# Convolution weights first, two supers' convolutions in the first step, key turns and weight requests moved

**Trace summary.** One profiled execution on the slowest core, in us unless ns is written; L12 is line 12 of the kernel. 1 busy time (PEld: TensorE's weight loads), 2 busy tenths in 40 slices (PEclk: granted clock), 3 DMA queues, 4 the chain that ended last, 5 costly groups with the idle time before them and its releaser, 6 DMA issues.

```text
span 1795.6 us, 27782 instructions; the slowest of 8 cores (1782.1 to 1795.6 us)
## 1 busy us (share of the span) xinstructions
PE 1622.6 (90%) x10088; PEld 933.9 (52%) x10212; DVE 906.5 (50%) x1444; ACT 753.8 (42%) x1697; POOL 479.1 (27%) x420
## 2 busy tenths in 40 slices
PE   3888899989799999999988879998969999999995
PEld 2666666654344544544466656666424445445442
DVE  1477667765242212217767766776624422122458
ACT  2454455553333243343255665555423332432431
POOL 3233233330100010007863432223201100100266
PEclk8999999999899999999989999999989999999998
DMA  9823412286823006036523230114594130320012
GB/s 148 196 39 49 93 42 48 54 147 87 169 68 71 24 27 115 13 61 115 101 53 60 48 50 18 25 24 83 89 183 99 38 75 22 73 60 13 16 79 105
DMA packets 96609, 129.22 MB, mean 72 GB/s; under 512 B 57696, under 2 KB 62176, under 8 KB 96480
## 3 DMA queue, kind: packets, MB, share of 16 engines
q0 software_dynamic: 26816, 74.46, 25.0%
q1 hardware_dynamic: 69664, 52.99, 11.0%
HBM read 143.81 MB, written 31.33 MB: 98 GB/s over the span
## 4 chain that ended last, share of the span: by engine, by line
PE 66%; ACT 8%; DMA 7%; POOL 7%; DVE 7%; issue 6%; ACTq 0%; DVEq 0%; POOLq 0%; SPq 0%
PE ps L584 25%; PE ps L612 22%; PE ps L348 8%; PE ps L492 7%; DMA arena<-xb 4%; DMA arena<-w_in 2%; POOL arena L1193 2%; POOL arena L1213 2%; POOL arena L1188 2%; PE ps L412 1%; DMA arena<-sh 1%; DVE arena L1103 1%; PE ps L414 1%; ACT arena L779 1%; POOL arena L1204 1%
## 5 line engine op out<-in xcount | busy, mean ns | idle before, releaser
L584 PE MATMUL ps<-arena 128*128 128x512 bf16 (+1 forms) x2560 | 486.2, 350 | 30.2 <-DMA arena<-xb 24.6
L612 PE MATMUL ps<-arena 128*128 128x512 bf16 x2104 | 468.3, 380 | 4.1 <-issue 0.4
L348 PE MATMUL ps<-arena 128*128 128x256 bf16 (+1 forms) x3456 | 390.8, 271 | 39.1 <-DMA arena<-w_in 33.3
L847 ACT ACTIVATE ps<-ps 128x512 f32<-128x512 f32 (+1 forms) x320 | 166.3, 520 | 518.5 <-PE ps L584 518.3
L584 PEld LDWEIGHTS ps<-arena 128*128 128x128 bf16 x2560 | 232.0, 99 | 279.5 <-issue 40.0
L348 PEld LDWEIGHTS ps<-arena 128*128 128x128 bf16 x3456 | 323.8, 100 | 90.8 <-issue 44.2
L612 PEld LDWEIGHTS ps<-arena 128*128 128x128 bf16 x2176 | 212.1, 98 | 250.2 <-issue 2.9
L1103 DVE TENSOR_TENSOR arena<-ps,arena 128x512 f32<-128x512 f32 x272 | 185.7, 688 | 250.7 <-PE ps L612 250.7
L492 PE MATMUL ps<-arena 128*128 128x512 bf16 x512 | 130.4, 412 | 56.4 <-ACT arena L714 51.0
L849 ACT ACTIVATE arena<-ps 128x512 bf16<-128x512 f32 (+1 forms) x320 | 170.9, 534 | 10.0
L1327 POOL TENSOR_TENSOR arena<-arena 128x512 f32<-128x512 f32 x32 | 34.6, 1080 | 526.0 <-DVE arena L1088 526.0
(11 more groups left out here) (116 smaller groups left out, 1624.0 us busy)
## 6 DMA issues: line engine op xcount, KB each, us to landing
arena<-w_ff POOLq DMA_DIRECT2D x32, 1024.0 KB, 14.5
arena<-w_in POOLq DMA_DIRECT2D x14, 1024.0 KB, 18.3
xb<-arena POOLq DMA_DIRECT2D x51, 256.0 KB, 3.0
arena<-xp SPq DMA_DIRECT2D x8, 1024.0 KB, 7.8
arena<-sh SPq DMA_DIRECT2D x32, 256.0 KB, 2.7
hs<-arena SPq DMA_DIRECT2D x32, 256.0 KB, 2.1
yp<-arena SPq DMA_DIRECT2D x16, 512.0 KB, 2.7
arena<-xpt POOLq DMA_DIRECT2D x8, 512.0 KB, 7.8
```

What stands on the lines that cost most here:

```text
L348: ins = e.matmul(ps_out, lhsT=w[:, dk, cols], rhs=xt[:, dk, 0:n], start=dk == 0, stop=dk == 7)
L584: ins = e.matmul(psum[b][:, 0:n], lhsT=F1[c % 4][:, dk, fc * 128:(fc + 1) * 128], rhs=xt, start=dk == 0, stop=dk == 7)
L612: ins = e.matmul(psum[b][:, 0:512], lhsT=HID[it % 2][:, ci * 4 + fk, j * 128:(j + 1) * 128], rhs=F2[c % 4][:, fk, half * 512:(half + 1) * ...
L847: e.activation(out=h, in_=h, func=AF.Relu)._wait_ge(*p_h.at(l, it, ci, fc)) \
```

**Starting point.**

| | us |
|---|---|
| median of 3 runs | 1814.21 (1799.49 to 1941.48) |
| profiled execution, slowest core's time | 1797.2 |
| its span (core 0) | 1795.6 |
| spans of the 8 cores | 1782.1 to 1795.6 |
| PE / DVE / ACT / POOL busy | 1622.6 / 906.5 / 753.8 / 479.1 |
| TensorE idle for the first `w_in` blocks (L348) | 33.3 |
| TensorE idle before the output projection, released by ACT L714 | 51.0 |
| TensorE idle before the MLP product L584, released by the DMA of `xb` | 24.6 |

**Reference program.**

```
q, f, i, g, B, C, h = split(x @ w_in)          # seven blocks of 512 columns
o = hgrn2(silu(q), log_f(f), 1 - f, i, state)  # 4 heads, gated linear recurrence in chunks of 64
o = o * rsqrt(mean(o*o) + eps) * onorm_g * silu(g)
y = B * conv3(C * h)                           # depthwise causal convolution of width 3
x = layer_norm(ALPHA * x + concat(o, y) @ w_out)
x = layer_norm(ALPHA * x + square(relu(x @ w_ff1)) @ w_ff2)
```

**Change tried.** Four edits.

1. POOL requests blocks 5 and 6 of `w_in` first, then `x` of the second super, then blocks 4 and 1, and only after its constants blocks 2, 0 and 3. SP's layer-norm rows wait for block 3 instead of block 4.
2. In layer 0, step 0 makes all convolution products of supers 0 and 1 ahead of everything else (TensorE, ACT and DVE); steps 0 and 1 then leave them out (`ahead`).
3. In every step the key turns stand behind `gate_c_h` 2, hence behind "w" 0 and the scores, and `state_product` 0 behind `gate_b` 2. ACT copies the keys (`key_rows`) after the tap of group 2; DVE adds the state (`add_state` 0) after the whole convolution.
4. Ahead of the requests for the `w_ff` chunks 1 and 2, POOL waits for the last transpose (`d_xt[4]`).

```
# TensorE, step()
+            if l == 0 and k == 0:
+                e.wait_ge(*d_win[5].at(0))
+                e.wait_ge(*d_win[6].at(0))
+                for cc in range(4):
+                    gate_c_h(l, 0, s, cc)
+                xtc_landed(e, l, 1, 1)
+                gate_c_h(l, 1, 1, 0)
+                e.wait_ge(*d_win[4].at(0))
+                gate_b(l, 0, s, 0)
+                gate_b(l, 0, s, 2)
+                gate_c_h(l, 1, 1, 1)
+                gate_b(l, 1, 1, 0)
+                gate_c_h(l, 1, 1, 2)
+                gate_c_h(l, 1, 1, 3)
+                gate_b(l, 1, 1, 2)
...
-            gate_c_h(l, k, s, 0)
-            e.wait_ge(*d_win[4].at(l))
-            gate_b(l, k, s, 0)
-            turn_keys(l, s, 0)
-            if s != SAMPLE:
-                turn_keys(l, s, 1)
-            gate_c_h(l, k, s, 1)
+            ahead = l == 0 and k < 2
+            if not ahead:
...
+                gate_c_h(l, k, s, 0)
+                e.wait_ge(*d_win[4].at(l))
+                gate_b(l, k, s, 0)
+                gate_c_h(l, k, s, 1)
             old("w", 0)
...
-            gate_c_h(l, k, s, 2)
+            if not ahead:
+                gate_c_h(l, k, s, 2)
+            turn_keys(l, s, 0)
+            if s != SAMPLE:
+                turn_keys(l, s, 1)
+            if not ahead:
+                gate_c_h(l, k, s, 3)
+                gate_b(l, k, s, 2)
             if s != SAMPLE:
                 state_product(l, s, 0)
-            gate_c_h(l, k, s, 3)
-            gate_b(l, k, s, 2)
             old("w", 1)
# ScalarE, step()
+            if l == 0 and k == 0:
+                for o in range(2):
+                    for cc in range(4):
+                        conv_in(0, o, o, cc)
+                        conv_tap(0, o, cc)
...
# VectorE, step()
+            if l == 0 and k == 0:
+                for o in range(2):
+                    for cc in (0, 2):
+                        conv_u(0, o, o, cc)
+                        conv_taps(0, o, o, cc)
+                        conv_u(0, o, o, cc + 1)
+                        conv_taps(0, o, o, cc + 1)
+                        conv_mix(0, o, o, cc)
+                        conv_mix(0, o, o, cc + 1)
...
-            conv_taps(l, k, s, 2)
+            if not ahead:
+                conv_taps(l, k, s, 2)
+                conv_u(l, k, s, 3)
+                conv_mix(l, k, s, 2)
+                conv_taps(l, k, s, 3)
+                conv_mix(l, k, s, 3)
             if both:
                 add_state(l, s, 0)
-            conv_u(l, k, s, 3)
-            conv_mix(l, k, s, 2)
-            conv_taps(l, k, s, 3)
-            conv_mix(l, k, s, 3)
# GpSimd
-        for b in (1, 2, 0):
+        for b in (5, 6):
             load_win(0, b)
+        load_x(1, ORDER[0][1])
+        load_win(0, 4)
+        load_win(0, 1)
...
-        for b in (5, 6):
-            load_win(0, b)
-        load_x(1, ORDER[0][1])
-        for b in (4, 3):
+        for b in (2, 0, 3):
             load_win(0, b)
         load_wout(0)
...
             e.wait_ge(*p_w.at(l, LAST, 1, 1))
+            e.wait_ge(*d_xt[4].at(l))
             load_f1(l, 1)
             load_f2(l, 1)
# SyncE
-                e.wait_ge(*d_win[4].at(0))
+                e.wait_ge(*d_win[3].at(0))
             e.dma_start(out=LNG, in_=ln_g[0][l:l + 1, :].to_broadcast([128, D])).then_inc(*d_ln.next(l, 0, 0))
```

More of the change, by code:

```diff
@@ L533, in step @@
             old("ms", 1)
-            e.wait_ge(*d_win[5].at(l))
-            e.wait_ge(*d_win[6].at(l))
-            gate_c_h(l, k, s, 0)
-            e.wait_ge(*d_win[4].at(l))
-            gate_b(l, k, s, 0)
-            turn_keys(l, s, 0)
-            if s != SAMPLE:
-                turn_keys(l, s, 1)
-            gate_c_h(l, k, s, 1)
+            ahead = l == 0 and k < 2
+            if not ahead:
+                e.wait_ge(*d_win[5].at(l))
+                e.wait_ge(*d_win[6].at(l))
+                gate_c_h(l, k, s, 0)
+                e.wait_ge(*d_win[4].at(l))
+                gate_b(l, k, s, 0)
+                gate_c_h(l, k, s, 1)
             old("w", 0)
@@ L815, in step @@
                              func=AF.Exp).then_inc(*a_dd.next(l, s))
-            conv_in(l, k, s, 0)
-            conv_tap(l, s, 0)
+            ahead = l == 0 and k < 2
+            if not ahead:
+                conv_in(l, k, s, 0)
+                conv_tap(l, s, 0)
+                conv_in(l, k, s, 1)
+                conv_tap(l, s, 1)
+                conv_in(l, k, s, 2)
+            if p0:
+                norm(l, 0, tile0)
+            if not ahead:
+                conv_tap(l, s, 2)
             key_rows(l, k, s, 0)
@@ L820, in step @@
                 key_rows(l, k, s, 1)
[L821 to L828, removed]
+            if not ahead:
+                conv_in(l, k, s, 3)
+                conv_tap(l, s, 3)
             output_gate(l, s, 0)
@@ L1046, in step @@
                 output(l, prv, 1)
[L1047 to L1052, removed]
+            ahead = l == 0 and k < 2
+            if not ahead:
+                conv_u(l, k, s, 0)
+                conv_taps(l, k, s, 0)
+                conv_u(l, k, s, 1)
+                conv_mix(l, k, s, 0)
+                conv_taps(l, k, s, 1)
+                conv_mix(l, k, s, 1)
             if p0:
@@ L1057, in step @@
                 mask(l, k, s, 1)
-            conv_u(l, k, s, 2)
+            if not ahead:
+                conv_u(l, k, s, 2)
             if p0:
                 whole_norm(l, 0, 2 * prv)
-            conv_taps(l, k, s, 2)
+            if not ahead:
+                conv_taps(l, k, s, 2)
[3 more added lines that the diff above has]
+                conv_mix(l, k, s, 3)
             if both:
                 add_state(l, s, 0)
-            conv_u(l, k, s, 3)
-            conv_mix(l, k, s, 2)
-            conv_taps(l, k, s, 3)
-            conv_mix(l, k, s, 3)
             if p1:
```

**Predicted.** TensorE is busy for nine tenths, so only its idle time can go: 7.4 (start) + 13 (layer 0's steps) + 25 (layer 1's steps) + 27.8 (`w_ff`) = 73 us off 1797.2, giving 1724 us; range 1700 to 1757.

**Outcome.** The edit saved 3.5% of the run time.

The changed kernel takes 1746.12 us, median of 4 runs (1725.17 to 1859.27); the kernel before took 1806.85 beside it. The ratio is 0.965 with a 95% interval of 0.954 to 0.976: faster, by 3.5%. The forecast was 1724 with a range of 1700 to 1757.

The account below looks back on a forecast made before the run.

Parts of the forecast that it names:

- Bounds, start: First two steps, layer 0: TensorE starts at 23.6, first step ends 4.0 us later, both together 7.4 us less.
- Layer 0's steps: Moved key turns in layer 0's further steps: only DVE's waits fall out, 13 us less, bounds 7 to 22.
- The step is a ring through DVE, ACT and POOL as much as through PE: Layer 0's steps: the other engines hold the step too, so only DVE's waits go, 1.0 us in three steps.
- hardly waited: Layer 0, step 7: DVE's waits read as only 0.19 and 0.38 us, with the projection at full clock.
- Layer 1's steps: Moved key turns in layer 1: 3.4 us in six steps, 2.2 in two, 25 us; bounds 8 to 42.
- nothing, or 0.5 us: Every step: cost of `add_state` 0 moved behind DVE's last mix; 0.5 us a step if ACT's copy comes late.
- `w_ff`: End of both mixer stages: without weights beside it the last transpose lands in about 5.7 us; 27.8 us less.
- The slow transpose: Rival, mixer stage ends: the transpose is slow by itself, 34 us remain, weights 3.7 us late; 1759, chance 0.10.
- the ring in layer 1: Rival: DVE, ACT and POOL hold layer 1's steps too, 15 us in all instead of 38; 1747, chance 0.12.
- let the clock swing between its levels: Rival, all steps: short stalls keep the clock low, each step keeps a slow projection, 25 us dearer; 1749, chance 0.08.
- The total: Whole kernel: 73 us less than the profiled execution's 1797.2, so 1724 us; the forecast has 0.62.
- that a median may lie above the profiled execution: Whole kernel: the profiled execution lay 17 us below the runs' median; the changed kernel's median may lie above its profile likewise.

Follow-up runs that it names:

- `add_state` early: Changed kernel with DVE's `add_state` 0 back behind the taps of group 2, where the kernel before had it; ratio 0.963 (0.954 to 0.972).
- the two edits that undo this: Changed kernel, `add_state` 0 back behind group 2's taps, layer norm tile 14 earlier on POOL; run with 48 convolution products behind the first queries: 1751.4 us, ratio 0.950.
- alone: Kernel before with only POOL's wait for the last transpose put ahead of the `w_ff` requests; ratio 0.988 (0.952 to 1.024).

**Why the prediction was right, and where it was not.**

- **Bounds, start.** Right but for one term: TensorE starts at 24.09 (23.6), 2.9 us of buffer waits (3), no block late, the queries 4.17 us late (4.0). The first step ends 5.2 us later, not 4.0: the slow clock behind that wait (6.33 for 5.40, and the scores) was not priced. The second step gained 11.0 (11.4).
- **Layer 0's steps: the step that failed.** "The step is a ring through DVE, ACT and POOL as much as through PE" priced 1.0 us in a step whose projection had run at full clock. Such steps gained 1.9 and 2.2, those with a slow one 3.0 and 3.5 (2.8 forecast). The reading behind it, that DVE "hardly waited" in step 7, was wrong. In that step of the kernel before (columns as in the earlier trace rows) DVE was busy for 31.80 of 40.67 us and waited eleven times, 7.9 us in all; the earlier trace rows show one of these waits, and the 0.38 there ends step 6:

```profile
310.47:351.14 40.67, 37.34 (x298) 27.42 (x298) 31.80 (x53) 21.98 (x54) 14.29 (x13) 1.00 0.23 53
```

  In the changed kernel the same step takes 38.79 us. Of the 1.9 less, 1.0 are waits of DVE, as forecast; 0.7 are one tap that had run beside a state product of POOL (last section) and no longer does. With `add_state` early that tap is as long as before, and the steady steps become only 0.1 to 0.4 us longer: DVE's work did not set the step. TensorE, busy for 37.95 of 38.79 us, is the bound now. Of the 9.0 us that the term is short on core 0, 4.8 are the sample group; on the medians of the cores that part was as forecast (4.7 for 4.4), and the term is short by 5.3.
- **Layer 1's steps.** The size per step was right where nothing else came in: 3.9, 3.9 and 4.8 in the last full steps, against 3.4. The term that failed is `add_state`, set at "nothing, or 0.5 us". Its followers were named, but not what is queued behind them: ACT's state copy stands ahead of a gate, POOL's state product ahead of two layer norms. On core 0 that cost the gain of two steps, and the clock cost that of the sample group's. By the medians of the cores the stage gained 21.2 of the 25, and 25.8 with the two edits that undo this.
- **`w_ff`.** Right in both layers and in mechanism (27.8 forecast, 27.1 in the change, 28.1 alone, on core 0). It was worked from the core with the longest waits: by the medians it is 24.1 in the change and 24.6 alone.
- **Rivals.** The slow transpose and the ring in layer 1 fell. The Trainium skill ("TensorE: Matmul & The Clock Gate", section "A second HAM failure mode: psum-queue depth-cycling") has frequent short idling between groups of matmuls let the clock swing between its levels. The trace does not agree: with stalls of 0.2 to 0.8 us at the turns and state products of each steady step the granted clock was 1.00. It fell behind some single waits, at the sample group and in the first steps.
- **The total** came out on core 0 by luck: two misses of opposite sign cancelled, 9 us too little in layer 0's steps and 6 too much in layer 1's. The median of the runs lies 22 us above it for the pair of cores with the lower clock; that a median may lie above the profiled execution had been said, but not by how much.

**What to carry to other kernels.**

For an instruction that is moved later, follow its consumers on each engine and list what is queued behind each of them; the followers themselves may be in no hurry. Work made ahead pays only as cover for a wait that exists: here the same convolutions cost 2 to 3 us with the key copies still waited for, brought 3 with them out of the way, and 0.7 to 2.6 more with a quarter of them behind the queries. Read a small change from milestone to milestone, and on all undisturbed cores: the timing's intervals, 1 to 7% wide, could not tell 1% here, and one core can stand several us from the median of the eight.

**What the runs showed of the hardware.**

A VectorE instruction with two inputs in SBUF waited for one of GpSimd's. In layer 1's first step of the changed kernel, first DVE and then POOL (core 0):

```profile
878.34 2.60 DVE L1013 SCALAR_TENSOR_TENSOR arena<-arena 128x256 f32<-128x256 f32 x1 [0.64 <-ACT arena L772]
...
889.59 0.48 DVE L1013 SCALAR_TENSOR_TENSOR arena<-arena 128x256 f32<-128x256 f32 x1 [0.64 <-ACT arena L772]
```

```profile
878.32 2.34 POOL L1222 TENSOR_TENSOR arena<-arena 128x1024 f32<-128x1024 f32 x1
```

The same instruction takes 0.48 us with POOL idle and ends 0.28 us after POOL's where they meet. So it is in step 7 of the kernel before, with the tap of the section above and POOL's state product (0.29 us):

```profile
345.07 1.15 DVE L986 SCALAR_TENSOR_TENSOR arena<-arena 128x256 f32<-128x256 f32 x1
```

```profile
344.85 1.08 POOL L1204 TENSOR_TENSOR arena<-arena 128x512 f32<-128x512 f32 x1
```

The Trainium skill ("SBUF — State Buffer", section "SBUF: two separate sides") says that the two share a port pair, taken for a whole instruction by whichever comes first; the rows agree.

Cores 2 and 3 had a granted clock of 0.81 over some 160 us with TensorE busy throughout. Cores 0 and 1, on the same die and as busy from 1230 to 1385, had 1.00 there. No run here shows what brings it on, and it stays open.
